# The last two row tiles' sums and norms placed ahead of later splits in the stage in front of a convolution

## The diff under test

Two hand-written lists of calls are put in another order. No instruction is added or removed, and TensorE's, GpSimd's and SyncE's lists stay as they are.

```diff
@@ ScalarE
                 square_sum(5)
                 square_normed(4)
                 affine(2)
+                square_sum(6)
                 scaled(4)
+                square_normed(5)
                 affine(3)
-                square_sum(6)
-                square_normed(5)
+                square_sum(7)
+                scaled(5)
+                square_normed(6)
                 affine(4)
-                scaled(5)
+                square_normed(7)
+                scaled(6)
                 affine(5)
-                square_sum(7)
-                square_normed(6)
+                scaled(7)
                 affine(6)
-                scaled(6)
                 affine(7)
-                square_normed(7)
-                scaled(7)
@@ VectorE
                 add(5)
                 norm(4)
                 split(0)
+                split(1)
                 add(6)
-                split(1)
                 norm(5)
                 inverse(4)
                 split(2)
                 add(7)
-                split(3)
                 norm(6)
                 inverse(5)
+                split(3)
+                norm(7)
                 split(4)
+                inverse(6)
                 split(5)
-                norm(7)
-                inverse(6)
+                inverse(7)
                 split(6)
                 split(7)
-                inverse(7)
```

## The program it belongs to

```python
    # end of the first block
    x = x + gate2[:, None, :] * moe        # moe: two expert rows a token, weighted and summed
    x = rms_norm(x, final_norm_g)
    # start of the second block
    h = modulate(rms_norm_2(x, norm_gains[i, 0]), sh_m, sc_m)   # norm * (1 + scale) + shift
    # short_conv_mixer(h, w_in, w_conv, w_out)
    bcv = h @ w_in                                   # 1024 x 3072
    gate_b, gate_c, v = jnp.split(bcv, 3, axis=-1)
    u = gate_c * v                                   # then a convolution of width 3 along tokens
    return (gate_b * conv) @ w_out
```

## Where the time went without the edit

| | before |
|---|---|
| device time, median of 3 runs | 2542.35 us (2533.3 to 2542.71) |
| profiled execution, its own time | 2540.86 us |
| span of the profiled execution | 2539.1 us, 31711 instructions |
| PE / PEld busy | 2331.5 us (92%) / 1883.9 us (74%) |
| DVE / ACT / POOL busy | 1827.6 us (72%) / 1282.7 us (51%) / 504.6 us (20%) |
| mean granted TensorE clock | 0.956 of full speed |

### Its profile

The page is one execution under the profiler, slowest core; times in us unless marked ns, Lnnn a source line. Parts: engine busy times, 40 slices in busy tenths (PEclk is TensorE's granted clock), DMA queues, the critical chain, the costliest instruction groups (busy, mean ns, idle before and its releaser), DMA issues. The chain is left out here.

```text
span 2539.1 us, 31711 instructions
## 1 busy us (share of the span) xinstructions
PE 2331.5 (92%) x10634; PEld 1883.9 (74%) x10634; DVE 1827.6 (72%) x2189; ACT 1282.7 (51%) x1721; POOL 504.6 (20%) x474
## 2 busy tenths in 40 slices
PE   4979997889798599999999869999999999999998
PEld 4757775677567388888888758887777888887886
DVE  6378886466586699999999776455357666664988
ACT  5236765466532388888887561111554333333444
POOL 0660000687000011111110120000023223323000
PEclk8989998899899699999999889999999999999999
DMA  6241121238465699999999954442423222337442
GB/s 252 73 139 50 43 70 46 90 87 303 157 196 199 215 411 411 412 411 412 411 412 412 354 205 134 123 125 88 140 72 88 78 74 81 93 109 262 159 140 109
DMA packets 234553, 485.30 MB, mean 191 GB/s; under 512 B 20881, under 2 KB 126814, under 8 KB 233950
## 3 DMA queue, kind: packets, MB, share of 16 engines
q1 hardware_dynamic: 200686, 364.37, 40.0%
q0 software_dynamic: 27440, 98.62, 11.5%
q10 hardware_dynamic: 6336, 21.11, 2.1%
HBM read 402.25 MB, written 76.55 MB: 189 GB/s over the span
## 5 line engine op out<-in xcount | busy, mean ns | idle before, releaser
L2262 ACT ACTIVATE e_w<-e_raw 128x1024 fp32r<-128x1024 f32 x384 | 406.6, 1062 | 123.1 <-PE e_pgu L113 57.5
L2198 DVE TENSOR_TENSOR e_w<-e_raw,e_w 128x1024 fp32r<-128x1024 f32 x384 | 451.4, 1220 | 17.1 <-ACT e_w L2262 10.7
L113 PE MATMUL e_pgu<-e_w,e_xt 128*128 128x512 f32 x1536 | 361.0, 394 | 4.2 <-DVE e_xt L2206 4.2
L113 PEld LDWEIGHTS e_pgu<-e_w,e_xt 128*128 128x128 f32 x1536 | 288.2, 189 | 64.7 <-DVE e_xt L2206 2.8
L113 PE MATMUL s_ps<-h,s_w 128*128 128x512 f32 x1152 | 266.7, 392 | 3.9 <-DVE h L2638 3.9
L113 PEld LDWEIGHTS s_ps<-h,s_w 128*128 128x128 f32 x1152 | 215.5, 188 | 50.4 <-DVE h L2638 5.2
L113 PE MATMUL w_ps<-w_out,w_ring 128*128 128x512 f32 x1056 | 245.4, 392 | 1.8 <-DVE w_ring L3430 1.8
L113 PEld LDWEIGHTS w_ps<-w_out,w_ring 128*128 128x128 f32 x1056 | 199.3, 189 | 44.9 <-DVE w_out L3437 2.2
L113 PE MATMUL w_ps<-w_out 128*128 128x512 f32 x924 | 214.7, 395 | 7.6 <-DVE w_out L3624 7.6
L113 PEld LDWEIGHTS w_ps<-w_out 128*128 128x128 f32 x924 | 176.0, 191 | 46.1 <-DVE w_out L3622 9.2
L113 PE MATMUL w_ps<-y,w_ring 128*128 128x512 f32 x816 | 195.9, 398 | 3.4 <-ACT w_h L3196 3.0
(11 more groups left out here) (467 smaller groups left out, 4110.8 us busy)
## 6 DMA issues: line engine op xcount, KB each, us to landing
e_raw<-in_w_expert_gate_dram SPq DMA_DIRECT2D x128, 512.0 KB, 12.7
e_raw<-in_w_expert_up_dram SPq DMA_DIRECT2D x128, 512.0 KB, 7.2
e_raw<-in_w_expert_down_dram SPq DMA_DIRECT2D x128, 512.0 KB, 12.8
w_raw<-in_ffn_w_gate_up_dram SPq DMA_DIRECT2D x48, 512.0 KB, 6.1
y_rows<-am_zrow SPq DMA_DIRECT2D x4, 4352.0 KB, 33.7
y_rows<-e_yo ACTq DMA_DIRECT2D x32, 512.0 KB, 6.7
section_rows<-in_ada_w_dram POOLq DMA_DIRECT2D x32, 512.0 KB, 4.0
raw_rows<-in_w_ada_dram POOLq DMA_DIRECT2D x24, 512.0 KB, 4.1
```

Of the source, the lines that this page charges most:

```text
L113: o = pe.matmul(out, stat[i], mov[j], start=start and n == 0, stop=stop and n == 2)
L2198: dve.tensor_tensor(w[1][:, slot % CUT], raw[:, slot], w[0][:, slot % CUT].bitcast(F32), ALU.subtract).then_inc(low, 1)
L2262: act.activation(w[0][:, slot % CUT], raw[:, slot], ACT.Copy).then_inc(high, 1)
```

## Forecast, written ahead of the run

TensorE, waiting for splits in the first half, bounds the kernel. Products 3 to 6 come +1.5, +2.3, +3.2, +3.1 us late; a removed wait returns 0.8, leaving +2.3 in all, 2544 us, range 2533 to 2550.

## Measured

Run time stayed within half a per cent, up by 0.21%.

The changed kernel took 2543.39 us (median of 12 runs, 2539.69 to 2546.97), the kernel before 2539.65 us (12 runs, 2533.3 to 2542.71). The ratio is 1.0021 with a 95% interval of 1.0014 to 1.0029, that is +5.3 us (3.6 to 7.4); the plain difference of the two medians is +3.7 us. The forecast was +2.3 us, 2544 us in all, inside 0.5% of before.

What follows compares the result with a forecast made beforehand.

Steps and rivals of the forecast that it cites:

- What bounds the stage, and the sum: First token half: TensorE waits for the splits; replayed delays sum to +2.3 us, carried to the end one to one.
- waits of about 5 us: TensorE's waits for L2638 in the first half should grow to about 5 us, else a handover is mis-sized.
- The earlier transfers: Last row tile's final-gain multiply starts earlier, so its store and later loads are issued 3.3 us earlier; costed at nothing.
- The step from products 3: norm(6) and inverse(5) ahead of split(3) on VectorE: products 3 start at 1494.01 instead of 1492.53, +1.5 us.
- the prediction's case against the gain: Products 3 already hang on split(3), waiting 0.65 us, and 1.5 us of norm and inverse go ahead of it.
- The removed wait: TensorE's wait for scaled(7) in turn(8) disappears before products 7, giving back 0.8 of the 3.1 us.
- Clock 1.00 throughout: Granted clock stays at 1.00 in the changed trace; 0.50 anywhere from 1492 to 1520 would make the prediction wrong.
- 2544 us: Whole-kernel forecast: 2540.86 plus 2.3 is 2543.2, carried to the median of three runs 2544.6, taken as 2544.
- The gain: Rival: early norms remove the waits in the first half, at best all four, −2.4 us, 2538.5 us; chance 0.07.
- the absorbed delay: Rival: TensorE's 2.06 us wait for the last split shrinks by the earlier lateness, 2540.9 us; chance 0.05.
- The clock that falls and returns: Rival: clock falls in the chopped stretch 1491.9 to 1503.5, two falls at most, +2.3 to +6 us; chance 0.10.
- A clock that stays down: Rival: clock stays at 1.2 GHz through the dense second half, 2553 us and up; chance 0.03.

Runs made afterwards that it cites:

- e7: Changed kernel again, no edit, against the kernel before: ratio 1.0020, about 0.0009 either way.
- e5: Changed kernel with split(3) put back directly behind add(7) on VectorE; ratio to before 1.0017 (1.0008 to 1.0025).
- e6: Kernel before with only norm(6) and inverse(5) moved ahead of split(3) on VectorE; ratio to before 1.0004 (0.9996 to 1.0013).
- e3: Changed kernel with affines 4 to 6 moved forward in ScalarE's list, VectorE's list kept; ratio to before 0.9994 (0.9985 to 1.0003).
- e1: Changed kernel again, no edit, against the kernel before: ratio 1.0015, about 0.0009 either way.
- e12: Changed kernel again, no edit, on the chip of the filler runs, against the kernel before: ratio 1.0018, about 0.0009 either way.
- e2: Changed kernel with six zero-weight matmuls in TensorE's wait ahead of products 3; ratio to before 1.0015 (1.0005 to 1.0024).
- e9: Changed kernel with six zero-weight matmuls in the wait for the last split; ratio to before 0.9997 (0.9988 to 1.0007).
- e4: VectorE's and ScalarE's lists both rearranged, splits 1 to 3 and affines 2 to 7 earlier; ratio to before 0.9988 (0.9979 to 0.9996).
- e8: Kernel before measured against itself as a control: ratio 1.0003 (0.9994 to 1.0011).

## Afterwards

### Why the prediction was right, and where it was not

*What bounds the stage, and the sum.* Right, to a few hundredths of a microsecond at each product set: +2.31 to +2.33 measured in four traces of the kernel, +2.3 forecast. That the shift passes on one to one is shown up to the eighth cc: from the first cc to the eighth it is 215.8 to 215.9 us in every trace. From there to the end it is 798.5 to 802.3 us in the four traces of the changed kernel and 800.8 and 801.0 in the two of before, so that a carry of a microsecond more or less could not be seen.

*The sign "waits of about 5 us".* Read off the rows it fails: e7 shows 1.62, 1.02, 0.78 and 0.75, or 4.2 us, the first trace 3.5 (its slow matmuls fill a part). The cause is the reckoning and no handover. The prediction set rows of before, whose idle starts at the modelled end of a set of 2.33 us, beside a replay that takes 2.16 us a set. By start times and 2.16 us a set, e7 waits 1.8 + 1.2 + 0.95 + 0.95 = 4.9 us.

*The earlier transfers.* The last row tile's multiply by the final gain starts at 1492.91, forecast 1494.07 less 1.14. That the transfers it releases are worth nothing was not tested by itself; up to the eighth cc no distance shows them.

*The step from products 3.* The row-by-row sum was right, but reading its "+1.5 us" for norm(6) and inverse(5) ahead of split(3) as a first instalment of the cost, as the prediction's case against the gain invites one to, would be wrong. e5 takes that step back and the kernel gets slower by 1.04 us; e6 does it alone and, but for the clock, gains 0.75. What costs is ScalarE's list: affines 4, 5 and 6 behind square_sum(7), scaled(5), square_normed(6) and (7). With them moved up (e3) products 7 come 0.73 us earlier than before. In a chain in which every term waits for the next, the lateness of one set is no price; only the last one's is.

*The removed wait.* Right: the wait for scaled(7) is gone and gives back 0.8 of 3.1 us.

*"Clock 1.00 throughout", and the chance of 0.10 for a fall.* Wrong, and the step of the prediction that failed: the sum has no term for the clock, and a clock of 0.50 between 1492 and 1520 was one of its own signs of being wrong. All six traces of the changed order, the two with added matmuls included, have a fall behind one of the two waits or behind both. I had taken the one window 1515 to 1520 as a sign that a wait of 2.06 us leaves the clock alone; it was one execution, and e1, e7 and e12 have the same wait with a fall. The Trainium skill, TensorE: Matmul & The Clock Gate, section "A second HAM failure mode: psum-queue depth-cycling", says that brief idling between groups of matmuls, if it comes often enough, makes the clock swing and that the returns cost. The traces of e1 and e6 agree in the fall and its cost, 1.6 and 1.2 us a time, though here one wait of about 2 us preceded each. Whether a fall costs depends on what stands behind it: behind the first wait of the changed kernel it was free (e1 with it, e7 and e2 without it reach products 7 at the same 22.7 us).

*The size.* +2.3 was forecast, +5.3 (3.6 to 7.4) measured, and +4.7 over four comparisons, known to about 1.1 either way if they are independent. The stage gives 2.3 and the fall behind the last wait 1.6 in four executions of five, 1.3 on average: 3.6. That the changed order has the fall more often than that of before is seen in five traces against two, which is a hint and no proof. About 1 us is left, which is no more than the noise, and nothing on record explains why e9 lost some 5 us rather than 1.3.

Later waits have falls of their own that come and go between executions. The stretch from the last `w_act` of L3476 to the first `w_rows_lo` of L3685 shows it: it took 214.9 to 215.1 us in the four traces in which the clock stayed at 1.00 there (the first trace, e2, e5, e6) and 217.0 to 219.6 in the ten in which it fell (in before 0.81 and 0.76 in 2342 to 2346 and 2346 to 2350, against 1.00 and 1.00 in the changed kernel). It is not tied to the change: three of four traces of the changed kernel have that fall, and both of before.

*2544 us.* That the changed kernel's 2543.4 lies so near it is luck. The prediction started from 2542.35, the median of three runs; over twelve runs the kernel before has 2539.65. What that start had too much, 2.7 us, and what the difference had too little roughly cancel.

*The rivals.* The gain and the absorbed delay did not occur in the stage. The clock that falls and returns did, together with the forecast, and the measured difference lies in that rival's +2.3 to +6 (two falls of 2 us would make it 6.3). Its place was half right: in the chopped stretch that it names the fall cost nothing, and the 1.6 us came from the wait for the last split, which it leaves out. A clock that stays down was not seen: each fall in the stage was over in about 3.4 us.

### What to carry to other kernels

Replay a hand-written order engine by engine, with durations from one trace and the handovers read off pairs of rows; here it gave the start of products 7 to 0.03 us for three orders (one of them in part by luck), to 0.3 us for a fourth, and missed a fifth by the 1.2 us of a fall of the clock; and it found a better order. Judge a move by where the last consumer ends up, not by the first one that becomes late. A wait of about 2 us on TensorE is priced twice, by itself and by a possible fall of the clock; in these runs the fall was free where further waits followed, and cost 1.2 to 1.6 us where dense work followed. One trace without a fall does not show that there is none in the next execution.

### What the runs showed of the hardware

The same idle stretch of 2.06 us in front of dense matmuls left the granted clock at 1.00 in some executions (before, the first trace of the changed kernel, e4, e6, e8) and let it fall to 0.50 for about 3.4 us in others (e1, e2, e3, e5, e7, e12). Filling 1.4 us of it with matmuls on zero weights left no fall in three of three traces; since before's order and e4's had none without them either, only e9 bears on it, and one trace is a hint. With such a fall in them two product sets in one piece took 5.99 to 6.14 us, where they take 4.39 at full clock. The windows put the start of each fall 0.1 to 1.4 us behind the end of the wait. A fall in front of dense work cost 1.5 to 1.6 us (1.2 in e6), where 3.4 us at half the clock would be 1.7.
